# One decoder layer on one core: small state-space products and turns placed between weight products, taps formed from paired groups

**Profile.** One profiled execution on the slowest core, in us unless ns is written; L12 is line 12 of the kernel. 1 busy time (PEld: TensorE's weight loads), 2 busy tenths in 40 slices (PEclk: granted clock), 3 DMA queues, 4 the chain that ended last, 5 costly groups with the idle time before them and its releaser, 6 DMA issues.

```text
span 1751.8 us, 23707 instructions
## 1 busy us (share of the span) xinstructions
PE 1675.0 (96%) x8158; PEld 1401.1 (80%) x8158; DVE 1294.4 (74%) x1028; ACT 1028.5 (59%) x831; POOL 447.2 (26%) x411
## 2 busy tenths in 40 slices
PE   6999999999993899999999999999999999999995
PEld 5899878888891688888888888888888888888883
DVE  5532632044526898999899999999899989998995
ACT  4212222052213577777777777777777777777773
POOL 4818996000003012211121112111211121111211
PEclk9979999599996899999999999999999999999997
DMA  5212122023254699999999999999999999999982
GB/s 198 74 47 96 52 72 97 0 88 144 97 203 182 257 363 377 362 376 368 365 377 371 372 371 356 380 372 370 366 369 370 362 373 368 378 372 366 371 322 102
DMA packets 75364, 477.66 MB, mean 273 GB/s; under 512 B 12832, under 2 KB 12960, under 8 KB 21120
## 3 DMA queue, kind: packets, MB, share of 16 engines
q1 hardware_dynamic: 62208, 448.11, 67.0%
q0 software_dynamic: 9808, 17.99, 4.3%
q10 hardware_dynamic: 3312, 11.06, 1.7%
HBM read 470.15 MB, written 23.07 MB: 282 GB/s over the span
## 4 chain that ended last, share of the span: by engine, by line
PE 93%; DVE 2%; DMA 2%; ACT 1%; issue 1%; ACTq 0%; POOL 0%; POOLq 0%; SPq 0%; DVEq 0%
PE bank L1523 20%; PE bank L1524 20%; PE bank L1527 20%; PE bank L1300 15%; PE bank L1317 5%; PE bank L1515 2%; PE bank L1505 2%; PE bank L1511 2%; PE bank L1361 1%; PE bank L1424 1%; PE bank L1422 1%; PE bank L1393 1%; PE bank L1426 1%; PE bank L1382 0%; DMA big<-h_rows,get 0%
## 5 line engine op out<-in xcount | busy, mean ns | idle before, releaser
L1086 DVE TENSOR_TENSOR w_lo<-ring,w_hi 128x2048 fp32r<-128x2048 f32 x384 | 873.0, 2287 | 66.2 <-ACT w_hi L797 57.1
L797 ACT ACTIVATE w_hi<-ring 128x2048 fp32r<-128x2048 f32 x384 | 737.4, 1920 | 258.7 <-PE bank L1527 258.5
L1523 PE MATMUL bank<-w_hi,x_hi 128*128 128x512 f32 x1032 | 403.9, 391 | 0.7 <-DVE x_lo L1201 0.7
L1524 PE MATMUL bank<-w_hi,x_lo 128*128 128x512 f32 x1032 | 403.6, 391 | 0.0
L1527 PE MATMUL bank<-w_lo,x_hi 128*128 128x512 f32 x1032 | 277.0, 390 | 0.0
L1524 PEld LDWEIGHTS bank<-w_hi,x_lo 128*128 128x128 f32 x1032 | 194.5, 188 | 41.6
L1527 PEld LDWEIGHTS bank<-w_lo,x_hi 128*128 128x128 f32 x1032 | 194.4, 188 | 41.1
L1523 PEld LDWEIGHTS bank<-w_hi,x_hi 128*128 128x128 f32 x1032 | 194.7, 189 | 40.0 <-DVE x_lo L1201 1.1
L633 POOL DMA_INDIRECT sums<-big,put x32 | 50.9, 1592 | 667.6 <-ACT big L851 667.6
L1523 PE MATMUL bank<-w_hi,a_hi 128*128 128x512 f32 x512 | 202.1, 395 | 0.0
L1524 PE MATMUL bank<-w_hi,a_lo 128*128 128x512 f32 x512 | 199.4, 389 | 0.0
(11 more groups left out here) (303 smaller groups left out, 2186.0 us busy)
## 6 DMA issues: line engine op xcount, KB each, us to landing
ring<-we SPq DMA_DIRECT2D x389, 1024.0 KB, 7.3
ring<-wt SPq DMA_DIRECT2D x33, 1024.0 KB, 4.8
big<-x ACTq DMA_DIRECT2D x8, 512.0 KB, 6.9
h_rows<-big ACTq DMA_DIRECT2D x4, 512.0 KB, 5.9
sums<-big ACTq DMA_DIRECT2D x4, 512.0 KB, 6.1
big<-sums SPq DMA_DIRECT2D x4, 512.0 KB, 5.5
out<-big SPq DMA_DIRECT2D x4, 512.0 KB, 2.7
big<-dmask SPq DMA_DIRECT2D x1, 1024.0 KB, 9.0
```

The costliest lines, as they stand in the source:

```text
L797: act.activation(w_hi[hi_slot(s)], ring[:, ring_slot(s), :], ACT.Copy).then_inc(w_rounded, 1)
L1086: TT(w_lo[slot], ring[:, slot, :], w_hi[hi_slot(s)].bitcast(F32), ALU.subtract).then_inc(w_split, 1)
L1523: MM(dst, hi[:, k0 + k, :], w_h[:, k, :], start=(first and k == 0), stop=False)
L1524: MM(dst, lo[:, k0 + k, :], w_h[:, k, :], start=False, stop=False)
```

**Old kernel.**

| | us |
|---|---|
| median of 3 runs | 1748.93 (1748.65 to 1752.53) |
| profiled execution, its own time | 1753.65 |
| its span | 1751.8 |
| TensorE busy | 1675.0 (96%) |
| VectorE, ScalarE, GpSimd busy | 1294.4, 1028.5, 447.2 |
| TensorE idle between 43.0 and 52.0, around `ua` and `ub` | 2.63 |
| TensorE idle ahead of the product that follows `rT`, at 250.7 | 3.50 |
| GpSimd waits for `kb`, until 122.3 | 36.4 |
| GpSimd's scan ends | 293.4 |

**Computes.**

```python
h = rms_norm(x, g)
u, q, k, v, g_ret, gate_a, gate_b = split(h @ w_in)      # 512, 512, 512, 1024, 1024, 1024, 1024
# s5_mixer: 32 groups of 16 channels, 64 complex states each
x_t = f * (B @ u_t);  s_t = abar * s_{t-1} + x_t          # scan over 512 tokens
y = real(C @ s_t) + d_skip * u;  z = gelu(y)
y_s5 = z * sigmoid(z @ w_glu + b_glu)
# retention, 4 heads (dk 128, dv 256), rotary on q and k
ret = head_group_norm(decayed_scores(q, k) @ v)
merged = sigmoid(gate_a) * (y_s5 @ w_a) + sigmoid(gate_b) * ((silu(g_ret) * ret) @ w_b)
x = x + merged @ w_out
x = x + moe(rms_norm(x))                                  # top 4 of 32 experts, clamped SwiGLU, width 1024
out = rms_norm(x)
```

**Change tried.** The jobs are put in another order. `q0` and `q1` come between `u` and `ua`, `q2` between `ua` and `ub`, and `q3`, `k0`, `k1` ahead of `hT`. The taps `kb` were 64 products over 64 states and 16 columns into two banks; now they are 32 products over 128 states and 32 columns into one bank, with a zero-padded table of C (`s5cc`) made by the host, and two of them follow each k step of `k2` and `k3`. `xs` comes after `v0` and `v1`. The turns `rT` stand beside `g2`, `g3`, `g4` and `g7`; the products `ys` beside `gb1` to `gb4`, one group of six TensorE instructions after each k step (three weight products); `yc` beside `gb5` and `gb6`, `yd` beside `gb7`. ScalarE and VectorE take their copies, roundings and splits in the matching order; Gelu and the split of z are cut into four parts.

```diff
@@ -99,26 +99,36 @@
 
 _jobs("xT", KD, "V")
 _jobs("u", 4, "A")
+JOBS.extend([("q0", "V"), ("q1", "V")])
 _jobs("ua", BT, "A")
+JOBS.append(("q2", "V"))
 _jobs("ub", 4, "V")
-_jobs("q", HEADS, "V")
-_jobs("k", HEADS, "V")
+JOBS.extend([("q3", "V"), ("k0", "V"), ("k1", "V")])
 _jobs("hT", 8, "A")
-_jobs("kb", 2, "V")
-_jobs("xs", 4, "V")
+JOBS.extend([("k2", "V"), ("k3", "V"), ("kb0", "V")])
 for _h in range(HEADS):
...
+    if _h == 0:
+        _jobs("xs", 4, "V")
     if _h:
...
-JOBS.extend((f"g{_i}", "A") for _i in range(2, KD))
-_jobs("rT", KD, "V")
+TURNED_BESIDE = {2: 0, 3: 2, 4: 4, 7: 6}
+for _i in range(2, KD):
+    if _i in TURNED_BESIDE:
+        JOBS.extend((f"rT{TURNED_BESIDE[_i] + j}", "V") for j in range(2))
+    JOBS.append((f"g{_i}", "A"))
 _jobs("ga", KD, "A")
-_jobs("ys", 4, "V")
-_jobs("yc", BT, "A")
+JOBS.append(("gb0", "A"))
+for _i in range(4):
+    JOBS.extend([(f"gb{_i + 1}", "A"), (f"ys{_i}", "V")])
+JOBS.extend((f"yc{_i}", "A") for _i in range(4))
+JOBS.append(("gb5", "A"))
+JOBS.extend((f"yc{_i}", "A") for _i in range(4, BT))
+JOBS.append(("gb6", "A"))
 _jobs("yd", 4, "V")
-_jobs("gb", KD, "A")
+JOBS.append(("gb7", "A"))
 _jobs("z", 4, "A")
 _jobs("yb", KD, "V")
...
+        c_pair = ring[:, 11, 0:1024].rearrange("p (a n) -> p a n", a=2)
...
-            pool.tensor_scalar(s5in[:, 1, :], s5in[:, 3, :], -1.0, 0.0, ALU.mult, ALU.add).then_inc(neg_c, 1)
...
-            pool.wait_ge(*full("kb1"))
+            pool.wait_ge(*full("kb0"))
...
+            act.wait_ge(cc_in, 16)
+            act.activation(c_pair[:, 1, :], c_pair[:, 1, :], ACT.Copy, scale=-1.0).then_inc(neg_c, 1)
...
@@ -712,12 +726,13 @@
                 act.activation(uT[:, c, :], bk(f"u{c}")[:, :], ACT.Copy).then_inc(act_emptied, 1)
                 if c % 2:
                     round_chunk_t(C_U + c // 2 + 2)
+            round_chunk_t(C_Q + 2)
             for r in range(BT):
                 act.wait_ge(*full(f"ua{r}"))
                 act.activation(ujr[0:NB, :, r, :], bk(f"ua{r}")[0:NB, :].rearrange("p (g c) -> p g c", g=NG),
                                ACT.Copy).then_inc(act_emptied, 1)
-            for n in range(C_Q + 2, C_V + 2):
-                round_chunk_t(n)
+            round_chunk_t(C_Q + 3)
+            round_chunk_t(C_K + 2)
             for i in range(8):
                 dst = (hTr, hTi)[i // 4]
                 act.wait_ge(*full(f"hT{i}"))
@@ -728,6 +743,7 @@
                 act.wait_ge(gn_var, h + 1)
                 act.activation(mv[:, :, 2], mv[:, :, 1], ACT.Sqrt).then_inc(gn_std, 1)
 
+            round_chunk_t(C_K + 3)
             act.wait_ge(*emptied("k3"))
             for c in range(4):
                 for i in range(2):
...
-            for r in range(BT):
+            def gate_b(k):
+                act.wait_ge(*full(f"gb{k}"))
+                act.activation(sigb[:, k, :], bk(f"gb{k}")[:, :], ACT.Sigmoid).then_inc(act_emptied, 1)
+                if k in (1, 3, 5):
+                    round_chunk_t(C_GB + k // 2 + 2)
+
+            def state_rows(r):
                 act.wait_ge(*full(f"yc{r}"))
                 act.activation(yjr[0:NB, :, 64 * r:64 * r + 64],
                                bk(f"yc{r}")[0:NB, :].rearrange("p (g r c) -> p r g c", g=4, r=BT),
                                ACT.Copy).then_inc(act_emptied, 1)
-            act.wait_ge(*emptied("yd3"))
+
+            for k in range(5):
+                gate_b(k)
+            for r in range(4):
+                state_rows(r)
+            gate_b(5)
+            for r in range(4, BT):
+                state_rows(r)
+            gate_b(6)
+            for c in range(4):
+                act.wait_ge(*emptied(f"yd{c}"))
+                step(act.activation(zT[:, c, :], zT[:, c, :], ACT.Gelu_apprx_tanh))
+                act.activation(z_hi[:, c, :], zT[:, c, :], ACT.Copy).then_inc(z_rounded, 1)
             act.dma_start(b2_s, b2).then_inc(moe_in, 16)
             act.dma_start(gvec, g_ffn.partition_broadcast(P)).then_inc(gf_in, 16)
-            step(act.activation(zT[:, :, :], zT[:, :, :], ACT.Gelu_apprx_tanh))
-            act.activation(z_hi[:, :, :], zT[:, :, :], ACT.Copy).then_inc(z_rounded, 1)
             act.wait_ge(*emptied("rT7"))
             for h in range(2):
                 act.activation(gs_hi[:, 4 * h:4 * h + 4, :], gs[:, 4 * h:4 * h + 4, :], ACT.Copy)\
                     .then_inc(gated_rounded, 1)
-            for k in range(KD):
-                act.wait_ge(*full(f"gb{k}"))
-                act.activation(sigb[:, k, :], bk(f"gb{k}")[:, :], ACT.Sigmoid).then_inc(act_emptied, 1)
-                if k % 2:
-                    round_chunk_t(C_GB + k // 2 + 2)
+            gate_b(7)
+            round_chunk_t(C_GB + 5)
...
-            for i in range(4):
-                dve.wait_ge(*full(f"ub{i}"))
-                dve.tensor_copy(ub[:, 8 * i:8 * i + 8, :].rearrange("p g j -> p (g j)"),
-                                bk(f"ub{i}")[:, :]).then_inc(dve_emptied, 1)
+
+            def token_blocks():
+                for i in range(4):
+                    dve.wait_ge(*full(f"ub{i}"))
+                    dve.tensor_copy(ub[:, 8 * i:8 * i + 8, :].rearrange("p g j -> p (g j)"),
+                                    bk(f"ub{i}")[:, :]).then_inc(dve_emptied, 1)
+
+            def taps():
+                dve.wait_ge(*full("kb0"))
+                dve.tensor_copy(k7, bk("kb0")[:, :]).then_inc(dve_emptied, 1)
+
...
+                    if (name, h) == ("q", 2):
+                        token_blocks()
+                    if (name, h) == ("k", 3):
+                        taps()
...
-            for odd in range(2):
-                dve.wait_ge(*full(f"kb{odd}"))
-                dve.tensor_copy(k7.rearrange("p (g o c) -> p g o c", o=2, c=GRP)[:, :, odd, :],
-                                bk(f"kb{odd}")[:, 0:GP * GRP].rearrange("p (g c) -> p g c", g=GP))\
-                    .then_inc(dve_emptied, 1)
...
-            for n in range(C_G + 2, C_GA + 2):
-                split_chunk_t(n)
+            split_chunk_t(C_G + 2)
             for k in range(KD):
+                if k in (4, 6):
+                    split_chunk_t(C_G + 1 + k // 2)
                 dve.wait_ge(*full(f"rT{k}"))
                 dve.wait_ge(*emptied(f"g{k}"))
                 STT(gs[:, k, :], bk(f"rT{k}")[:, :], prm("ret_gn", k), gs[:, k, :],
                     ALU.mult, ALU.mult).then_inc(dve_emptied, 1)
-            for n in range(C_GA + 2, C_GB + 2):
+            for n in range(C_GA + 1, C_GB + 2):
                 split_chunk_t(n)
             for i in range(4):
                 dve.wait_ge(*full(f"ys{i}"))
                 dve.tensor_copy(ysb.rearrange("p (g o) j -> p g o j", o=2)[:, 8 * (i // 2):8 * (i // 2) + 8, i % 2, :],
                                 bk(f"ys{i}")[:, :].rearrange("p (g j) -> p g j", g=8)).then_inc(dve_emptied, 1)
+                if i % 2 == 0:
+                    split_chunk_t(C_GB + i // 2 + 2)
+            split_chunk_t(C_GB + 4)
+            by_r = lambda ap: ap.rearrange("p (j r) -> p r j", r=BT)
+
+            def split_z(c):
+                dve.wait_ge(z_rounded, c + 1)
+                TT(z_lo[:, c, :], zT[:, c, :], z_hi[:, c, :].bitcast(F32), ALU.subtract).then_inc(z_split, 1)
+
             for c in range(4):
                 dve.wait_ge(*full(f"yd{c}"))
-                by_r = lambda ap: ap.rearrange("p (j r) -> p r j", r=BT)
                 STT(by_r(zT[:, c, :]), by_r(uT[:, c, :]), prm("d_skip", c),
                     bk(f"yd{c}")[:, :].rearrange("p (r j) -> p r j", r=BT),
                     ALU.mult, ALU.add).then_inc(dve_emptied, 1)
-            dve.wait_ge(z_rounded, 1)
-            TT(z_lo[:, :, :], zT[:, :, :], z_hi[:, :, :].bitcast(F32), ALU.subtract).then_inc(z_split, 1)
+                if c:
+                    split_z(c - 1)
+            split_z(3)
             for h in range(2):
                 dve.wait_ge(gated_rounded, h + 1)
                 v = slice(4 * h, 4 * h + 4)
                 TT(gs_lo[:, v, :], gs[:, v, :], gs_hi[:, v, :].bitcast(F32), ALU.subtract).then_inc(gated_split, 1)
-            for n in range(C_GB + 2, C_GLU + 2):
-                split_chunk_t(n)
+            split_chunk_t(C_GB + 5)
...
-            def channel_major(name, c0, rhs, k_tiles, first, jobs=None):
-
+            def channel_major(name, c0, rhs, k_tiles, first, jobs=None, aside=None):
 
                 r_hi, r_lo = rhs
                 per = CH // k_tiles // P
                 for m in jobs or range(sum(1 for j, _ in JOBS if j.rstrip("0123456789") == name)):
-                    if m % per == 0:
-                        w_h, w_l = chunk(c0 + m // per, k_tiles)
+                    w_h, w_l = chunk(c0 + m // per, k_tiles)
                     b = start(f"{name}{m}")
                     cols = slice((m % per) * P, (m % per + 1) * P)
                     for k in range(k_tiles):
@@ -1299,7 +1341,10 @@
                         for n, (w, r) in enumerate(((w_h, r_hi), (w_h, r_lo), (w_l, r_hi))):
```

(146 more changed lines are left out.)

**Estimate beforehand.** TensorE was taken as the bound where the change acts, with its clock halved in two closed stretches. Gains of 20 + 15 + 2 + 4 + 6 + 2 = 49 us, less waits, net 44: 1705 us, range 1696 to 1718.

**Effect.** About level: a run takes 0.47% more time than it did.

The kernel after takes 1760.26 us (1759.54 to 1761.08, 6 runs) where the kernel before, timed beside it, takes 1752.33 us (1748.65 to 1755.63, 6 runs): ratio 1.0047, with a 95% interval of 1.0032 to 1.0061. The profiled span is 1759.2 us against 1751.8.

What follows compares the result with a forecast made beforehand.

Steps and rivals of the forecast that it cites:

- If the weight products keep the clock at 2.4 GHz, 20 us go on the outputs: State outputs: 31 groups at 1.59 us each; beside weight products that keep full clock, about 31 x 0.64 = 20 us go.
- GpSimd's scan ends about when TensorE needs it, 1 to 3 us of wait: GpSimd's scan starts about 20 us earlier, lasts 171 us, ends about when TensorE needs it; 1 to 3 us of wait.
- The way to the other side: Thin products between weight products halve the clock for the mixed stretches too; ends at 1765 us; slower given 0.02.
- The taps, 15 us: Taps: 128 instructions take 21.7 us, partly at half clock; 64 at full clock cost 6.6 us, so 15 us go.
- State contributions, turns of u, turned heads, 12 us together: Gains on TensorE: state contributions after the taps about 2 us, idle time and sagging clock around turns of u 4, turned heads 6.
- The turns back of y: The turns back on TensorE give about 2 of their 8 us.
- The two waits forecast behind the gates: Given back: sigmoid product of z waits about 2 us for Gelu and split; retention product may wait 1 for ScalarE.
- The net forecast of 44 us less: Whole kernel: gains of 49 us less the time given back in waits, net 44 us, to 1705 us.

**Why the prediction was wrong.**

**The main cause.** The new order made TensorE wait 6.2 us for GpSimd's scan just ahead of the state outputs. During that wait the granted clock fell to its lower level, 1.2 GHz (0.50). The mix that followed, six thin instructions of the state outputs after every three gate products, did not raise it again. So all of it, 95.7 us, ran at half clock, and with it 96 gate products that had run at full clock before. With the wait removed (the scan's last step left out) the same mix ran at 1.00 in 52.9 us, and the kernel took 1709.8 us against 1760.26. With the wait kept and even longer (11.6 us), but 24 weight products between it and the mix, the clock was back after 3.5 us and the kernel took 1724.88 us. With the outputs alone put back into a closed stretch it took 1740.49 us.

The Trainium skill, page "TensorE: Matmul & The Clock Gate", section "Part 1: The HAM clock gate", lists two levels of the clock, 1.2 and 2.4 GHz, with the lower one for an idle engine. The traces agree: 0.74 over the 5.6 us of the wait, then 0.50 without a break.

**"If the weight products keep the clock at 2.4 GHz, 20 us go on the outputs": right in size, wrong in its condition.** Mixed steps at full clock cost 1.64 us, so outputs and gate products together take 52.9 us in place of 72.1, 19 us less. The prediction asked only whether thin products between weight products halve the clock. In this mix they neither halved it nor restored it. It did not ask at which clock the mix would start, and so its term of 20 us became a loss of 23.6: the mix took 95.7 us in place of 72.1.

**"GpSimd's scan ends about when TensorE needs it, 1 to 3 us of wait": this step failed, and its price even more than its length.** The wait was 6.2 us. GpSimd was freed 14.9 us earlier, not 20, and needed 178 us, not 171: its own DMA copies held it 7.3 us and not 3.5, and its instructions took 3.5 us longer in all. The prediction priced this meeting at the length of the wait. What it cost was those 6.2 us and, far more, the 43 us between 95.7 and 52.9. The hint was in the profile before. After the 3.5 us wait behind the turned heads, weight products ran at 0.50 for 5.3 us and lost 2.8 us, a loss that the prediction listed as a gain to be had, and did not apply to the wait that it forecast itself. How short a wait would have spared the clock, no run here shows. In the kernel before, two gaps of 1.9 and 0.7 us around the turns of u, with the turns behind them, were already followed by a clock of 0.50 from 51.8 to 54 us.

**The way to the other side** was named, half clock in the mixed stretches, at 1765 us, and a slower kernel was given 2 chances in 100. It came in half: the mixed taps held 1.00, the mixed outputs did not. The trigger was the wait, not the thinness that the prediction blamed. That the measured 1760.3 us lies so near 1765 is in part luck: the 18 us of slow taps in that sum did not come, and the longer wait and the small losses below made up for much of them.

**The taps, 15 us: right.** As 64 instructions beside `k2` and `k3` they take 18.4 - 48 x 0.227 = 7.5 us in place of 21.7, a gain of 14.2, at a clock of 1.00: 0.117 us each, where the forecast had 0.103 and 6.6 us.

**State contributions, turns of u, turned heads, 12 us together: right within about 3 us.** From the first product of `u` to that of `v`, with the 4 us of the moved contributions added, 90 us are left of 108.5, a gain of 18.6 where taps, contributions and turns of u were to give 21. The turned heads gave 6.0 (22.6 at the end of `ga`, less the 16.6 standing before), as forecast.

**Small costs.** The first weight chunk is asked for at 9.5 us in both kernels but is rounded at 16.4 us and not 14.4, so 2.0 us are lost at the start. The new 0.5 MB table of C is loaded among the transfers ahead of it. That is the likely cause; no run takes it away. The products of `u` then run at 0.50 until about 27 us, behind a wait of 6.0 us where it was 4.3, and lose about 1 us more than before (the 144 products up to the turns of u take 35.7 us, 3.0 over the steady rate, where 96 took 23.65, 1.9 over). The turns back of y were to give 2 of their 8 us and gave nothing: beside 72 gate products they cost 8.4 us, as their first 3.5 us are still at half clock. In the run without the wait for the scan they cost 6.6. The two waits forecast behind the gates, 2 us for Gelu and split and 1 for ScalarE, were nearly absent: TensorE stood still for 0.5 us ahead of the last part of z, and for no time that the profile lists ahead of the retention product. Timeline of TensorE after:

```profile
408.08 0.39 PE L1342 MATMUL bank<-z_hi,w_lo 128*128 128x512 f32 x1
408.94 0.50 PE L1342 MATMUL bank<-z_hi,t_hi 128*128 128x512 f32 x1 [0.48 <-DVE z_lo L1069]
```

The net forecast of 44 us less was thus nearly what the kernel without the wait brings: 1709.8 us, 39.5 below the kernel before, against a forecast of 1705. That kernel leaves out the scan's last step, so it shows what the wait costs, not a time to be had.

**What to carry to other kernels.**

A mix of thin and dense products can hold TensorE's clock and yet not bring it back, as the mix of outputs and gate products did here. Where such a mix follows a point at which TensorE may wait, put purely dense work between the wait and the mix, or move the wait to where dense work comes next: here the move of one gate product (24 weight products) behind the wait took 35 us off. When a reordering makes TensorE earlier at a meeting point with a slower engine, price the wait as its length plus the slow clock over all that follows until something brings the clock back, and compute the slower engine's end with its DMA waits in it.

**What the runs showed that was not expected.**

One and the same instruction stream ran for 52.9 us at 1.00 and for 95.7 us at 0.50, with no change of level inside either stretch: this mix showed no clock of its own, only the one that it inherited.

Not all thin products behave so. In the kernel before, the closed outputs started at full clock at 296.8 us, without a wait ahead, and were at 0.50 after about 4 us; the closed taps went from 1.00 at 100.5 us to 0.50 at 106. But the state contributions right behind those taps, thin products in a closed stretch too, found the clock at 0.50 and left it at 1.00. Windows of the kernel before:

```profile
122.20:126.00 3.80, 3.80 (x72) 3.80 (x74) 1.28 (x3) 0.00 (x0) 3.28 (x6) 0.50 0.02 4
127.00:127.90 0.90, 0.90 (x35) 0.83 (x29) 0.69 (x1) 0.00 (x0) 0.82 (x2) 1.00 0.00 0
```

And in the kernel after, the mix that follows the outputs, four turns of y after every six weight products, brought the clock back without dense work on its own:

```profile
381.68:385.00 3.32, 3.32 (x11) 2.51 (x10) 0.00 (x0) 0.59 (x1) 0.00 (x0) 0.50 0.00 0
385.00:388.00 3.00, 3.00 (x18) 2.49 (x17) 0.00 (x0) 0.96 (x2) 0.00 (x0) 0.92 0.00 0
```

What sets these apart from the outputs, no run here separates. Weight products alone brought the clock back in 3.5 us after an 11.6 us wait, in 5.3 us after a 3.5 us wait, and in about 6 us after 53 us of closed outputs at half clock. Interleaving as such cost next to nothing: 1.64 us a step, where three weight products (0.68) and a thin group (0.95) make 1.63.
